# One fp32 kernel of two layers: the gate and up products of expert positions with three token groups, in matmuls of 64 and 32 stationary columns

## The diff under test

At positions 4, 5 and 6, which have three groups, the first two groups now share matmuls of 64 stationary columns in G0, U0, G1 and U1, and the third keeps four of 32 columns. Both forms follow one another within each of the eight slices `kt`. The first position keeps three single groups. ScalarE lays the tokens out for this with six copies where one did it, and VectorE forms the paired groups' product of gate and up in four instructions of 32 partitions for each group, where one of 128 partitions did it.

```diff
--- before.py
+++ after.py
@@ -68,7 +68,7 @@
 POS_RANK = (0, 7, 1, 6, 2, 3, 4, 5)
 RANK_CAP = tuple(TOK * POS_G[POS_RANK.index(r)] for r in range(N_EXP))
 G_SUM = tuple(sum(POS_G[:i]) for i in range(N_EXP + 1))
-PAIRED = tuple(g % 2 == 0 for g in POS_G)
+PAIRS = tuple(g // 2 * 2 if i or g % 2 == 0 else 0 for i, g in enumerate(POS_G))
 REGION = 3 * P
 WIDTH = (512, 384)
 TILES = tuple(4 * w // P for w in WIDTH)
@@ -353,10 +353,20 @@
         bandr = hc.rearrange("p b (g n) -> p b g n", n=P)
         lg = tmp[:, 0, 0:256]
 
+        def half_of(i):
+
+            return flat2(hTf1)[:, (i % 2) * KT * P:(i % 2 + 1) * KT * P]
+
+        def pair_tokens(i):
+
+            half = half_of(i)
+            return (half[:, 0:2 * KT * TOK].rearrange("p (t g n) -> p t g n", g=2, n=TOK),
+                    half[:, 2 * KT * TOK:3 * KT * TOK].rearrange("p (t n) -> p t n", n=TOK))
+
         def tokens(i):
 
             n = 2 * TOK if POS_G[i] == 2 else TOK if POS_G[i] == 3 else 4 * TOK
-            half = flat2(hTf1)[:, (i % 2) * KT * P:(i % 2 + 1) * KT * P]
+            half = half_of(i)
             return half[:, 0:KT * TOK * POS_G[i]].rearrange("p (f n) -> p f n", n=n)
 
         def conv_tmp(t):
@@ -1276,7 +1286,16 @@
                             .then_inc(s[done], 1)
                     return
                 act.wait_ge(s["xg_turned"], N_EXP * p + i + 1)
-                q = 8 // (2 * groups) if groups != 3 else 4
+                if groups == 3:
+                    rows = flat2(ps[:, 6:8, :])[:, 0:2 * groups * P].rearrange("p (j n q) -> p q j n", n=TOK, q=4)
+                    two, one = pair_tokens(i)
+                    for q, first, last, g, kt in ((0, 0, 6, 0, 0), (1, 0, 2, 0, 6), (1, 2, 6, 1, 0), (2, 0, 4, 1, 4),
+                                                  (2, 4, 6, 2, 0), (3, 0, 6, 2, 2)):
+                        cut = slice(kt, kt + last - first)
+                        done = nc.scalar.activation(two[:, cut, g] if g < 2 else one[:, cut], rows[:, q, first:last], ACT.Copy)
+                    done.then_inc(s["xg_hi"], 1)
+                    return
+                q = 8 // (2 * groups)
                 nc.scalar.activation(tokens(i).rearrange("p (q j) n -> p q j n", q=q),
                                      flat2(ps[:, 6:8, :])[:, 0:2 * groups * P].rearrange("p (j n q) -> p q j n", n=P // q, q=q),
                                      ACT.Copy).then_inc(s["xg_hi"], 1)
@@ -1953,7 +1972,7 @@
                     part, at = part_at(i, f"U{c}", g), chunk_at(i, c, g)
                     dve.wait_ge(s["part_done"], PASS_PARTS * p + part + 1)
                     dve.wait_ge(s["silu_ready"], hbase + PASS_CHUNKS * p + at + 1)
-                    if PAIRED[i]:
+                    if g < PAIRS[i]:
                         for k in range(4):
                             src, dst = slice(TOK * k, TOK * k + TOK), slice(TOK * (2 * (g % 2) + k // 2), TOK * (2 * (g % 2) + k // 2) + TOK)
                             last = VT(hm[dst, g - g % 2 + k % 2, 0:w], sgm[at % SILUS][src, 0:w], ps[src, part % 4, 0:w], ALU.mult)
@@ -1963,9 +1982,9 @@
                             turn_hidden(p, i, c, g)
                         continue
                     VT(hm[:, g, 0:w], sgm[at % SILUS][:, 0:w], ps[:, part % 4, 0:w], ALU.mult).then_inc(s["h_ready"], 1)
-                    if g:
+                    if g > PAIRS[i]:
                         turn_hidden(p, i, c, g - 1)
-                if not PAIRED[i]:
+                if POS_G[i] > PAIRS[i]:
                     turn_hidden(p, i, c, POS_G[i] - 1)
 
             dve.wait_ge(s["route_ready"], 2)
@@ -2628,14 +2647,16 @@
                         part = part_at(i, phase, g)
                         if kt == 0:
                             bank_free(p, part)
-                        if PAIRED[i]:
+                        if g < PAIRS[i]:
+                            pair = half_of(i)[:, HB * kt:HB * kt + HB] if POS_G[i] == 3 else xT[:, kt, HB * (g // 2):HB * (g // 2) + HB]
                             for j in range(2):
-                                last = MM(ps[HB * j:HB * j + HB, part % 4, 0:w], xT[:, kt, HB * (g // 2):HB * (g // 2) + HB],
+                                last = MM(ps[HB * j:HB * j + HB, part % 4, 0:w], pair,
                                           wt[:, kt % 2, 2 * (g % 2) + j, :], start=kt == 0, stop=kt == KT - 1)
-                        for j in range(0 if PAIRED[i] else 4):
-                            last = MM(ps[TOK * j:TOK * j + TOK, part % 4, 0:w],
-                                      xT[:, KT * g + kt], wt[:, kt % 2, j, :],
-                                      start=kt == 0, stop=kt == KT - 1)
+                        else:
+                            for j in range(4):
+                                last = MM(ps[TOK * j:TOK * j + TOK, part % 4, 0:w],
+                                          xT[:, KT * g + kt], wt[:, kt % 2, j, :],
+                                          start=kt == 0, stop=kt == KT - 1)
                         if kt == KT - 1:
                             last.then_inc(s["part_done"], 1)
                     if kt % 2 == 1 and kt < KT - 1:
```

## What the kernel has to compute

```python
D_MODEL = 1024; D_FF = 7 * D_MODEL // 2; N_EXP = 8; TOP_K = 2

def _swiglu(h, wg, wu, wd):
    return (jax.nn.silu(h @ wg) * (h @ wu)) @ wd

def _moe_swiglu(h, w_router, w_gate, w_up, w_down):
    logits = (h @ w_router).astype(jnp.float32)
    top_v, top_i = lax.top_k(logits, TOP_K)
    top_w = jax.nn.softmax(top_v, axis=-1)
    gates = jnp.sum(jax.nn.one_hot(top_i, N_EXP, dtype=jnp.float32) * top_w[..., None], axis=-2).astype(h.dtype)
    out = jnp.zeros_like(h)
    for e in range(N_EXP):
        out = out + gates[..., e:e + 1] * _swiglu(h, w_gate[e], w_up[e], w_down[e])
    return out
```

## Baseline

| | |
|---|---|
| median of three runs | 1377.66 us |
| the profiled execution's own time | 1374.0 us |
| its span | 1372.3 us |
| TensorE busy | 1330.0 us, 97% |
| VectorE busy | 460.0 us, 34% |
| ScalarE busy | 282.5 us, 21% |
| granted TensorE clock, mean | 0.995 |
| chain of waits, TensorE's share | 90% |
| chain: L2636, L2633, L2663, L2670 | 21%, 17%, 15%, 4% |
| moved by DMA | 499.87 MB, mean 364 GB/s |

### Its profile

How to read it: one execution, slowest core, us unless ns; L and a number is a source line. 1 busy time by engine, 2 the same in 40 slices (tenths; PEclk the granted TensorE clock), 3 DMA queues, 4 the chain that set the end, 5 groups by cost and what they waited for, 6 DMA issues and landing times.

```text
span 1372.3 us, 23172 instructions
## 1 busy us (share of the span) xinstructions
PE 1330.0 (97%) x10170; PEld 705.9 (51%) x10170; DVE 460.0 (34%) x568; ACT 282.5 (21%) x365; POOL 116.2 (8%) x196
## 2 busy tenths in 40 slices
PE   5999999999999999999999999999999999999997
PEld 2997677688888874333333333333333333333342
DVE  2756344678887853101201401401101100100313
ACT  2674534543444333000000000000000000000011
POOL 6200142233000001000000000000000000010010
PEclk9999999999999999999999999999999999999998
DMA  9844934799988879899999999999999999999996
GB/s 383 307 161 152 381 127 180 270 362 367 345 316 316 328 292 412 332 377 428 426 426 429 427 412 423 422 405 428 428 424 429 426 424 427 429 423 426 426 428 248
DMA packets 104774, 499.87 MB, mean 364 GB/s; under 512 B 10513, under 2 KB 14302, under 8 KB 76902
## 3 DMA queue, kind: packets, MB, share of 16 engines
q1 hardware_dynamic: 85424, 459.16, 82.5%
q0 software_dynamic: 5664, 21.01, 3.9%
q10 hardware_dynamic: 13590, 18.29, 3.7%
HBM read 478.74 MB, written 19.69 MB: 363 GB/s over the span
## 4 chain that ended last, share of the span: by engine, by line
PE 90%; DMA 4%; DVE 3%; ACT 2%; issue 1%; ACTq 0%; DVEq 0%; SPq 0%
PE ps L2636 21%; PE ps L2633 17%; PE ps L2663 15%; PE ps L463 5%; PE ps L465 5%; PE ps L464 5%; PE ps L2670 4%; DMA ring_a<-in_moe_down 3%; PE ps L2010 2%; PE ps L2025 2%; PE ps L2170 1%; PE ps L2171 1%; PE ps L2172 1%; DVE w_lo L404 1%; PE ps L2127 1%; DMA raw<-in_w_mod 1%
## 5 line engine op out<-in xcount | busy, mean ns | idle before, releaser
L404 DVE TENSOR_TENSOR w_lo<-raw,w_hi 128x2048 fp32r<-128x2048 f32 x60 | 147.2, 2457 | 65.0 <-ACT w_hi L400 65.0
L2636 PE MATMUL ps<-ring_a,hTf 128*32 128x512 f32 (+1 forms) x1488 | 146.7, 552 | 0.0
L400 ACT ACTIVATE w_hi<-raw 128x2048 fp32r<-128x2048 f32 x59 | 112.8, 1914 | 108.0 <-PE ps L465 100.6
L1965 DVE TENSOR_TENSOR hm<-gate_bc,ps 128x384 f32<-128x384 f32 (+1 forms) x16 | 9.4, 586 | 345.6 <-PE ps L2636 345.4
L2633 PE MATMUL ps<-raw,hTf 128*64 128x512 f32 (+1 forms) x624 | 123.8, 553 | 1.0 <-DMA raw<-in_moe_up 1.0
L1959 DVE TENSOR_TENSOR hm<-gate_bc,ps 32x384 f32<-32x384 f32 (+1 forms) x56 | 34.0, 608 | 267.1 <-PE ps L2633 266.2
L2636 PEld LDWEIGHTS ps<-ring_a,hTf 128*32 128x32 f32 x1488 | 48.0, 110 | 96.8 <-issue 93.8
L463 PE MATMUL ps<-w_hi,hTh 128*128 128x512 f32 x232 | 91.6, 395 | 0.4 <-DVE w_lo L404 0.4
L465 PE MATMUL ps<-w_lo,hTh 128*128 128x512 f32 x232 | 90.4, 390 | 0.0
L464 PE MATMUL ps<-w_hi,hTl 128*128 128x512 f32 x232 | 90.4, 389 | 0.0
L2633 PEld LDWEIGHTS ps<-raw,hTf 128*64 128x64 f32 x624 | 44.2, 137 | 78.1 <-issue 74.9
(11 more groups left out here) (458 smaller groups left out, 1844.3 us busy)
## 6 DMA issues: line engine op xcount, KB each, us to landing
raw<-in_moe_down SPq DMA_DIRECT2D x22, 2048.0 KB, 22.5
ring_a<-in_moe_down SPq DMA_DIRECT2D x20, 2048.0 KB, 18.6
raw<-in_w_mod SPq DMA_DIRECT2D x36, 1024.0 KB, 7.8
ring_a<-in_moe_up SPq DMA_DIRECT2D x14, 2048.0 KB, 19.0
raw<-in_moe_gate SPq DMA_DIRECT2D x13, 2048.0 KB, 18.4
ring_b<-in_moe_down SPq DMA_DIRECT2D x13, 2048.0 KB, 19.5
ring_a<-in_moe_gate SPq DMA_DIRECT2D x11, 2048.0 KB, 24.6
raw<-in_moe_up SPq DMA_DIRECT2D x10, 2048.0 KB, 14.8
```

Of the source, the lines that this page charges most:

```text
L400: nc.scalar.activation(w_hi[:, w % SPLIT], raw[:, slot % RAW], ACT.Copy).then_inc(s["hi_ready"], 1)
L404: nc.vector.tensor_tensor(w_lo[:, w % SPLIT], raw[:, slot % RAW], w_hi[:, w % SPLIT].bitcast(F32), ALU.subtract).then_inc(s["lo_ready"], 1)
L2636: last = MM(ps[TOK * j:TOK * j + TOK, part % 4, 0:w], xT[:, KT * g + kt], wt[:, kt % 2, j, :], start=kt == 0, stop=kt == KT - 1)
```

## Forecast, written ahead of the run

TensorE's matmul streaming was taken to bound the expert stage; 21 us of switches plus 3 of bank waits less 5 regained made 19 us, so about 1397 us, 8 times in 10 between 1379 and 1408 us.

## Measured

The edit cost 1.4% of the run time.

The changed kernel takes 1394.2 us, the median of four runs (1393.65 to 1396.99). The kernel before, run beside it, takes 1375.67 us (1373.45 to 1378.65). The ratio is 1.0141, with a 95% interval of 1.0122 to 1.0161: slower by 18.5 us. The prediction was 1397 us.

What follows compares the result with a forecast made beforehand.

Steps and rivals of the forecast that it cites:

- The pairing saves no streaming.: TensorE, expert stage: one group and slice takes 0.872 us in 32 columns and 0.874 us paired; only the instruction count falls.
- The price of a switch: TensorE, each slice of positions 4 to 6: 64 to 32 columns and back costs about 0.22 us, 96 times, 21 us.
- VectorE's products hold PSUM banks longer where U0 follows U1: VectorE's four products per paired group release banks later: two or three more waits, about 3 us.
- What comes back at the end: TensorE's waits for transfers at the end, 3.7 + 2.4 us: slower TensorE lets transfers catch up, some 5 us return.
- the sum of 19 us: Whole kernel: 21 us of switches plus 3 of bank waits less 5 coming back, so about 1397 us.
- The other side: Switch free at equal widths, fewer instructions, smoother slice starts: about 1374 us; within 0.5% had 0.16, faster by more 0.06.
- ScalarE's six copies: ScalarE's laying out of the tokens: the copies lie behind the down product and cost nothing.

## Looking back

### Why the prediction was right, and which of its terms were not

**The main cause.** The change made the kernel 18.5 us slower (1375.67 to 1394.2 us) because TensorE is what the expert stage waits for, and each of the 96 slices at the three changed positions now changes from matmuls of 64 stationary columns to 32 and back, which costs 0.285 us each time. By the trace 92 such switches are new in sum, and they cost TensorE 26.5 us; two new waits for PSUM banks cost 3.0 more, and 8.0 us came back in the last two down products, which wait for weights. With the third group's matmuls in 64 columns too (over the pair's tokens, its own products left out), and all else of the change kept, the kernel took 1372.84 us beside 1374.85 for the kernel before (ratio 0.9973 to 1.0002). With the instructions of the change ordered so that 48 of the switches fell away, it took 1379.71 us, 4.9 us over the kernel before instead of 18.5.

**"The pairing saves no streaming."** This held. A slice of three groups takes 2.575 us in 32 columns alone and 2.57 us in 64 columns alone. TensorE's instructions fell by 768, and that brought nothing.

**The price of a switch.** The prediction read it from the down products, which already changed form once a unit, as 5.45 us less the same work at uniform rates, and got 0.22 us, 21 us for 96. This term was mis-sized: a switch costs 0.285 us, and together they cost 26.5 us. The count of 96 was slightly too high: at four of the twelve products the matmuls ahead already had 64 columns, and 92 switches were new. The uniform rates had been taken as busy time over instructions (0.218 and 0.109 us), and the busy time of a group counts the tail of its last matmul at each place where the group stops: a run of 144 was busy for 15.63 us, and the next began after 15.45. From start to start, 64-column matmuls run at 0.214 us (16 in 1363.50 - 1360.07 = 3.43 us) and 32-column ones at 0.1073 us (144 in 15.45 us). The same down product then shows 5.45 - 3.43 - 1.72 = 0.30 us, near to what the new slices cost.

**VectorE's products hold PSUM banks longer where U0 follows U1.** Forecast about 3 us for two or three more waits, and this held: two new waits of 1.2 us, and each of the two slices with one took 4.35 us instead of 2.86, 3.0 us together. The kernel whose third group also ran in 64 columns kept these waits. It needed 2.65 us more than before from position 4 to the last D0, and in its total that doesn't show, since its last two down products took 31.7 us instead of 34.65.

**What comes back at the end.** Forecast 5 us, it was 8.0 us in the profiled executions (34.65 to 26.7 us for the last two down products). The waits for weights account for 4.3 of them. The forecast left out that TensorE ran behind those waits at a lower granted clock (0.66 and 0.79 in two stretches of 5 us), which cost 3.4 us more. That this part comes back isn't sure in every execution: with 27.1 us of added matmuls 16 matmuls still took 5.35 us behind a wait of 2.31 us, at a granted clock of 0.66, while with 9.0 us added no such run of 16 took more than 3.65 us.

**Luck in the sum.** Two terms were too small with opposite signs, 21 for 26.5 and 5 for 8. They nearly cancelled, and that is luck. The sum also lacked the wait of 1.0 us for weights of `moe_up`, which went away, and an early part that ran 1.0 us faster in this trace. So the sum of 19 us held against 19.6 us between the spans and 18.5 us between the medians. Of the 2.8 us between the forecast of 1397 us and the 1394.2 measured, 2.0 are the kernel before, which took 1375.67 us beside it and not the 1377.66 that the forecast started from.

**Is the amount really a matter of TensorE's time?** 27.1 us of matmuls without any switch, added at the same positions to the kernel before, gave 1394.71 us, 19.9 us more than beside it, and 9.0 us at one position gave 3.2 us. Both show that what is lost on TensorE here is paid less some 6 to 7 us, with some 3 us of noise in the larger one.

**The other side.** That the switch would cost nothing where both forms have the same width was wrong: 512 columns paid 0.285 us and 384 columns 0.29. ScalarE's six copies in place of one, which the forecast put at nothing, were never taken away alone. But TensorE is not seen to wait for them in any trace, and the kernel that kept them without the switches needed only 2.65 us more up to the last D0, about the size of its new waits for PSUM banks (3.2 us, less a wait of 1.0 us for weights that is gone).

**Why a switch costs.** The trace of the changed kernel shows that the weight load runs ahead of its matmuls within a form, and not across a change of form. These are its weight loads, with 64 columns first and 32 in the last row:

```profile
1031.26 0.20 PEld L2653 LDWEIGHTS ps<-ring_a,hTf 128*64 128x64 f32 x4 [0.84 <-issue]
1031.74 0.14 PEld L2653 LDWEIGHTS ps<-ring_a,hTf 128*64 128x64 f32 x2 [0.29 <-issue]
1032.17 0.14 PEld L2653 LDWEIGHTS ps<-ring_a,hTf 128*64 128x64 f32 x2 [0.28 <-issue]
1033.12 0.16 PEld L2657 LDWEIGHTS ps<-ring_a,hTf 128*32 128x32 f32 x8 [0.81 <-issue]
```

and these its matmuls in the same stretch:

```profile
1031.26 1.94 PE L2653 MATMUL ps<-ring_a,hTf 128*64 128x512 f32 x8
1033.12 0.64 PE L2657 MATMUL ps<-ring_a,hTf 128*32 128x512 f32 x4
```

Loads follow at 0.43 us, one pair of matmuls ahead, up to 1032.17 us. The next would be due at 1032.60 us. It starts at 1033.12 us, together with the first matmul of the new form and only about as the last of the old form leaves the array (1031.26 + 1.94 = 1033.20 us, a modelled end). Where the third group also runs in 64 columns, the loads keep their 0.43 us from the pair to the third group and back. The Trainium skill, "TensorEngine Tiling (Array Packing)", section "Key Properties", says that changing the tiling mode, and not just the tile, drains TensorE. The trace agrees: the load waits for about the end of the old form, and two such changes cost 0.285 us. That it is a drain is read from the trace and that rule; the experiments show only that the price hangs on the number of changes.

### What to carry to other kernels

Matmuls of 32 and of 64 stationary columns side by side fill the array alike, so merging narrow ones into wider ones saves nothing while TensorE streams without a gap; order the work so that each form runs long, since each change there and back cost 0.285 us here. Take rates from start to start within an unbroken run in the timeline, not as busy time over instructions. Where transfers and TensorE are both near full, look at the stage that waits for data last: it gives back part of its waits, and at times the time lost to a lower clock behind them, so that a loss elsewhere is paid in part. Of 9.0 us about 3 were paid here, of 27.1 about 20. A small loss can so be missed in the total; take it from the timeline ahead of that stage.

### What was not expected of the hardware

- The price of a change of form doesn't follow the width of the moving side: 0.285 us with 512 columns, 0.29 us with 384, and 0.30 us between 512 and 256 in the down products.
- A wait of 2.4 us can cost more than itself. Behind one, in the kernel before, 16 matmuls took 5.29 us instead of 3.6, at a granted clock of 0.66 over 5 us; that is a mean between the full level of 2.4 GHz and the lower one of 1.2 GHz. Behind a wait of 0.88 us the next 16 took 3.65 us. The length of the wait isn't all: in the kernel with 9.0 us of added matmuls, 16 matmuls took 3.65 us behind a wait of 2.44 us.
